# The low parts of w_out in the prompt's output projection: made by GpSimd instead of VectorE, with the table loads set between them

**Trace summary.** The page is one execution under the profiler, slowest core; times in us unless marked ns, Lnnn a source line. Parts: engine busy times, 40 slices in busy tenths (PEclk is TensorE's granted clock), DMA queues, the critical chain, the costliest instruction groups (busy, mean ns, idle before and its releaser), DMA issues.

```text
span 3489.0 us, 52494 instructions
## 1 busy us (share of the span) xinstructions
PE 3291.3 (94%) x21126; PEld 2991.5 (86%) x21126; DVE 2140.0 (61%) x2356; ACT 1758.4 (50%) x1823; POOL 590.2 (17%) x616
## 2 busy tenths in 40 slices
PE   5899999999899999998969999999999999999995
PEld 4677777778778877886769999999999999999995
DVE  5645344454442354234977777777777777777766
ACT  5553443454552256224345555555655555555554
POOL 1046126201421023401010000000000000000101
PEclk8999999999999999998979999999999999999997
DMA  7676565577314421442677898888898888889987
GB/s 268 227 268 210 179 216 205 205 247 255 112 45 149 163 88 31 161 153 100 218 234 245 272 282 271 276 265 256 266 284 275 278 271 258 260 264 289 292 283 281
DMA packets 545054, 776.31 MB, mean 223 GB/s; under 512 B 16240, under 2 KB 409680, under 8 KB 536240
## 3 DMA queue, kind: packets, MB, share of 16 engines
q1 hardware_dynamic: 507072, 616.60, 54.0%
q0 software_dynamic: 37872, 158.16, 14.0%
HBM read 708.51 MB, written 66.19 MB: 222 GB/s over the span
## 4 chain that ended last, share of the span: by engine, by line
PE 81%; DVE 7%; ACT 4%; DMA 4%; issue 3%; POOL 1%; SPq 0%; ACTq 0%; DVEq 0%; POOLq 0%
PE PS L893 31%; PE PS L643 14%; PE PS L895 12%; PE PS L830 11%; PE PS L776 2%; PE PS L753 2%; DVE wlo L1282 2%; PE PS L589 2%; PE PS L590 1%; ACT whi L976 1%; PE PS L683 1%; PE PS L794 1%; PE PS L762 1%; PE PS L903 1%; PE PS L876 1%
## 5 line engine op out<-in xcount | busy, mean ns | idle before, releaser
L893 PE MATMUL PS<-xT,hi_f 128*128 128x320 f32 x4096 | 1059.3, 346 | 6.0 <-DVE xT L1605 3.4
L1620 DVE TENSOR_TENSOR lo_f<-raw_f,hi_f 128x2048 fp32r<-128x2048 f32 x384 | 878.7, 2289 | 282.7 <-ACT hi_f L1187 282.0
L895 PE MATMUL PS<-xT,lo_f 128*128 128x160 f32 x4096 | 966.8, 236 | 0.0
L1282 DVE TENSOR_TENSOR wlo<-raw,whi 128x2048 fp32r<-128x2048 f32 x204 | 478.4, 2361 | 622.3 <-ACT whi L976 621.8
L1187 ACT ACTIVATE hi_f<-raw_f 128x2048 fp32r<-128x2048 f32 x384 | 734.0, 1911 | 189.5 <-PE PS L895 89.1
L895 PEld LDWEIGHTS PS<-xT,lo_f 128*128 128x128 f32 x4096 | 783.6, 191 | 0.0
L893 PEld LDWEIGHTS PS<-xT,hi_f 128*128 128x128 f32 x4096 | 770.0, 188 | 6.6 <-issue 3.8
L976 ACT ACTIVATE whi<-raw 128x2048 fp32r<-128x2048 f32 x204 | 387.4, 1915 | 574.4 <-PE PS L830 309.2
L893 PE MATMUL PS<-hid,hi_f 128*128 128x320 f32 x2048 | 537.0, 348 | 8.2 <-DVE yT L1705 7.3
L895 PE MATMUL PS<-hid,lo_f 128*128 128x160 f32 x2048 | 484.0, 236 | 0.0
L893 PEld LDWEIGHTS PS<-hid,hi_f 128*128 128x128 f32 x2048 | 385.8, 188 | 9.1 <-DVE yT L1705 7.9
(11 more groups left out here) (314 smaller groups left out, 4586.0 us busy)
## 6 DMA issues: line engine op xcount, KB each, us to landing
raw_f<-w_gate SPq DMA_DIRECT2D x128, 1024.0 KB, 6.3
raw_f<-w_up SPq DMA_DIRECT2D x128, 1024.0 KB, 6.5
raw_f<-w_down SPq DMA_DIRECT2D x128, 1024.0 KB, 5.6
raw<-w_ada SPq DMA_DIRECT2D x96, 1024.0 KB, 5.1
raw<-w_in SPq DMA_DIRECT2D x60, 1024.0 KB, 5.3
raw<-w_out SPq DMA_DIRECT2D x48, 1024.0 KB, 5.2
arena_ab<-x_sample POOLq DMA_DIRECT2D x8, 1024.0 KB, 12.4
arena_cd<-x_sample POOLq DMA_DIRECT2D x8, 1024.0 KB, 7.2
```

Of the source, the lines that this page charges most:

```text
L893: nc.tensor.matmul(PS[:, b + m, 0:2 * CAP], hi_f[:, n % NSPL_F, r, w], x, start=(kt == 0), stop=False, skip_group_check=True)
L895: ins = nc.tensor.matmul(PS[:, b + m, 0:CAP], lo_f[:, n % NSPL_F, r, w], x[:, 0:CAP], start=False, stop=(kt == last_kt), skip_group_check= ...
L1282: nc.vector.tensor_tensor(wlos[slot(n)], raws[slot(n)], whis[slot(n)].bitcast(F32), ALU.subtract).then_inc(lo_ok, 1)
L1620: nc.vector.tensor_tensor(lo_f[:, n % NSPL_F], raw_f[:, n % NRAW_F], hi_f[:, n % NSPL_F].bitcast(F32), ALU.subtract).then_inc(f_lo_ok, 1)
```

**Starting point.**

- time, median of 3 runs: 3487.16 us (3479.8 to 3489.3)
- the profiled execution: time, span: 3490.86 us, 3489.0 us
- busy, whole span: TensorE, VectorE, ScalarE, GpSimd: 94%, 61%, 50%, 17%
- stretch of the prompt's output projection: about 1650 to 1757 us from the start
- in 1650 to 1757 us: TensorE, VectorE, ScalarE, GpSimd busy: 98.67, 102.06, 35.08, 14.33 us

**Reference program.**

```python
# one layer, D_MODEL = 2048, 256 prompt rows, 1024 sample rows, 16 experts, float32
mix = jnp.concatenate([context_attention(q, k, v, sink_logits[l]),
                       pool_mixer(p, pool_w[l], pool_scale[l])], axis=-1) @ w_out[l]   # the output projection
xp = xp + g1 * mix                                             # prompt; the sample has the same with its own g1
h = modulate(rmsnorm(xp, norm_ffn[l]), sh2, sc2)
xp = xp + g2 * expert_choice_ffn(h, ...)
...
def expert_choice_ffn(h, w_router, w_gate, w_up, w_down):
    affin = jax.nn.softmax((xt @ w_router).astype(jnp.float32), axis=-1)
    gates, idx = lax.top_k(affin.T, cap)                       # sample: 128 of 1024 rows for each expert
    xs = xt[idx]
    ...
```

**Change tried.** In tc 2 VectorE leaves out its `split_lo`, and GpSimd makes these 14 low parts (`lo_part`), one for each piece, waiting for the high part and for the low part before it. GpSimd's other work of the stretch is set between them: the sample's tables (three loads of 1 MB) behind the first low part of the second block, the prompt's tables in four groups behind later ones, the store of a block's rows behind the second low part of the next block, and the load of new rows behind its fourth. `expert_tables` is cut into `sample_tables` and `prompt_tables(q)`; what is loaded is the same.

```diff
                     for kg in range(4):
-                        if 4 * cc + kg >= NOUT:
+                        if 4 * cc + kg >= NOUT and tc < 2:
                             split_lo()
...
+            def lo_part(n):
+
+                pool.wait_ge(hi_ok, n + 1)
+                pool.wait_ge(lo_ok, n)
+                nc.gpsimd.tensor_tensor(wlos[slot(n)], raws[slot(n)], whis[slot(n)].bitcast(F32),
+                                        ALU.subtract).then_inc(lo_ok, 1)
...
-            def expert_tables():
+            def sample_tables():
                 for dst, m in ((a2_s, 4), (s2_s, 3)):
                     table(dst[:], 0, m).then_inc(tab_in, 16)
                 dma(y_s[:], t["norm_ffn"][0].partition_broadcast(P)).then_inc(tab_in, 16)
-                for q in range(Q):
-                    r, s = slice(q * CAP_P, (q + 1) * CAP_P), slice(q * DQ, (q + 1) * DQ)
-                    for dst, m in ((a2_p, 4), (s2_p, 3)):
-                        dma(dst[r, :], mod_d[1, m * D + q * DQ:m * D + (q + 1) * DQ].partition_broadcast(CAP_P)).then_inc(tab_in, 16)
-                    dma(y_p[r, :], t["norm_ffn"][0, s].partition_broadcast(CAP_P)).then_inc(tab_in, 16)
+
+            def prompt_tables(q):
+                r, s = slice(q * CAP_P, (q + 1) * CAP_P), slice(q * DQ, (q + 1) * DQ)
+                for dst, m in ((a2_p, 4), (s2_p, 3)):
+                    dma(dst[r, :], mod_d[1, m * D + q * DQ:m * D + (q + 1) * DQ].partition_broadcast(CAP_P)).then_inc(tab_in, 16)
+                dma(y_p[r, :], t["norm_ffn"][0, s].partition_broadcast(CAP_P)).then_inc(tab_in, 16)
...
-                else:
-                    expert_tables()
                 for cc in range(4):
                     u = 4 * tc + cc
+                    if tc == 2:
+                        for kg in range(4):
+                            if 4 * cc + kg >= NOUT:
+                                lo_part(D0 + 4 * u + kg)
+                            if cc == 1 and kg == 0:
+                                sample_tables()
+                            if cc >= 1 and kg == 2 or cc == 2 and kg == 0:
+                                prompt_tables(cc - 1 if kg else 3)
+                            if cc and kg == 1:
+                                store_x1(u - 1)
+                            if cc and kg == 3:
+                                free_x1(u - 1)
+                                if u + 1 < 12:
+                                    load_x1(u + 1)
+                        if cc == 3:
+                            store_x1(u)
+                        continue
                     store_x1(u)
-                    if u < 11:
-                        free_x1(u)
-                    if u + 2 < 12:
-                        load_x1(u + 2)
+                    free_x1(u)
+                    load_x1(u + 2)
```

**Outcome.** Run time stayed within half a per cent, up by 0.34%.

The changed kernel takes 3495.11 us, the median of 22 runs (3479.85 to 3508.44), against 3487.22 us for the kernel before in as many (3473.4 to 3495.26). The ratio is 1.0034, with a 95% interval of 1.0024 to 1.0044, or 11.9 us more (0.0034 x 3487.22; 8.4 to 15.3 us); the two medians alone lie 7.9 us apart. The profiled execution took 3489.06 us, one of the shorter ones; single executions of either kernel differ by 20 to 30 us, so the stretch of the change is compared by itself. In this execution the stretch began at 1630.36 us, in the profiled one of the kernel before at 1647.94, though what lies ahead of it is the same program; that is why an execution with a longer stretch is not a longer one here.

The account below looks back on a forecast made before the run. In the output projection's stretch of about 105 us, VectorE's low parts were taken to pace TensorE. A gain of 6 us and a loss of 4 us summed to -2 us, giving 3485 us, range 3475 to 3495 us.

Parts of the forecast that it names:

- a gain of 6 us in the first block: First column block of the prompt's output projection: low parts no longer stand behind two selection rounds, about 6 us gained.
- the loss of 4 us: Later column blocks: less slack behind a late weight load, and 3 MB of sample's tables among those loads, 4 us together.
- most of TensorE's 7.8 us of waits for low parts at the start: Output projection: TensorE waited 7.8 us for low parts, close to all that can be won, 0.22%, most at the start.
- 3.8 to 4.7 us for GpSimd's low part: GpSimd's subtraction of 2048 elements, estimated from its 1024 element operations at 3.8 to 4.7 us, against VectorE's 2.29 us.
- 6.1 us for a piece: Two-buffer cycle of high part, low part, TensorE's piece and handshakes: 12.2 us for two pieces, against VectorE's 6.08 us.
- Its way to the slow side: GpSimd slows beside VectorE's selection: low part 6.8 us, cycle 7.3 us for 14 pieces, kernel near 3500 us; slower chance 0.12.
- The experts would begin as much earlier or later as the stretch ends: Experts behind the projection: they start earlier by the 2 us gained and keep their length.

**Why the prediction was wrong.**

The prediction added a gain of 6 us in the first block and a loss of 4 us behind it to 2 us less, 3485 us, with a range of 3475 to 3495 us. The changed kernel took 3495.11 us, just outside, and 11.9 us more than the kernel before (8.4 to 15.3). Both terms failed. By TensorE's timeline in one execution of each kernel, the gain of 6 us was a loss of 2.9 us, and the loss of 4 us was 12.6 us.

The main cause of the slowdown is the two halves of the change together: 3 MB of the sample's tables are loaded in the second block, between the weight loads, while GpSimd makes the low parts in 4.58 us instead of VectorE's 2.29 us. With the tables loaded ahead of the first block and GpSimd still making the low parts, the kernel took 1.0009 of the time before (0.9994 to 1.0025); with VectorE making them and the tables in the second block, 1.0008 (0.9995 to 1.0022), or 1.0000 (0.9987 to 1.0012) when they were issued ahead of the weight load; with both, 1.0034 (1.0024 to 1.0044). Either half undone takes most of the loss away. That the two do not simply add up is not shown by these times, whose intervals are too wide, but by the lengths in the traces, one execution of each kernel. Counting the 16 pieces of w_out in this stretch from 0, four to a block, the projection from piece 4 on took 82.0 us before, 82.0 us with GpSimd alone changed, 81.9 to 84.2 us with the tables alone moved, and 94.6 us with both.

How the two meet is read in the changed kernel's trace. The load of piece 6 (the third of the second block) was issued at 1658.52, and TensorE was ready for that piece at 1671.35 (it began at 1680.24 after a wait of 8.89). From landing to the first product, high part, low part and handshakes took 6.57 us (1673.67 to 1680.24), so the load had 6.3 us to land (1671.35 - 1658.52 - 6.57). It took 15.15 us, since two weight loads, three tables and 1 MB of stored rows were in flight and the DMA engines were full. In the run with VectorE's low parts and the tables ahead of the load, the same way from landing took 4.4 us (1679.74 to 1684.13), and TensorE was ready for the piece 12.7 us after the issue (1668.86 to 1681.57). So a load had 8.3 us there, and 10.4 us before it cost anything new, because in the kernel before, too, TensorE waits 2.1 us for this piece: VectorE adds the block before to the residual rows ahead of that low part. The load took 10.88 us and cost 0.4 us.

The slower low part is only a part of the 8.9 us. Against the wait of 2.6 us in that run they are 6.3 us more: 2.2 us are the longer way from landing to the product (6.57 against 4.39), and 4.3 us are the load itself (15.15 against 10.88), less 0.1 us by which TensorE was ready later. An estimate from the same figures: with VectorE's low part a load of 15.15 us would have cost 4.8 us (15.15 - 10.4), so its slack would not have hidden it either. The move to GpSimd also changed what the load met. In the changed kernel the tables went out 0.08 us ahead of it and 1 MB of the block's rows was stored from 6.1 us behind its start (1664.63), as VectorE, without the low parts, had these rows done at 1658.8; in the other run the tables went out 3.1 us ahead, the rows were done at 1677.6, and the store came 9.3 us behind the start. Which of the two made the load 4.3 us longer was not tried.

- **The prediction took 6 us of gain in the first block, since the first low part of VectorE begins only at 1658.70, behind two rounds of the selection.** This step failed, and its sign was wrong: from the start of piece 0 to that of piece 4 it went from 23.8 to 26.7 us. It put most of TensorE's 7.8 us of waits for low parts at the start, but the trace of the kernel before has 0.27 and 0.30 us of them in the first block and 6.3 us in three waits of 2.1 us in the later blocks, so there were no 6 us to be won there. The high part that the low part of 1658.70 needs ends at 1657.45, because ScalarE may write it only when TensorE has used piece 0; the two rounds delayed the low part by 1.25 us and no more. GpSimd began its first low part 9.5 us after piece 0 began (piece 0 itself took 7.0 us there at a partly lower clock, mean 0.77, and 5.8 us before), VectorE 9.2 us, and then GpSimd's takes twice as long. All three kernels with GpSimd's low parts show 26.7 to 26.8 us there, all three with VectorE's 23.8 to 24.1 us.
- **It estimated 3.8 to 4.7 us for GpSimd's low part and 6.1 us for a piece, no better than VectorE's 6.08 us.** The low part was right: 4.50 to 4.63 us were measured. (The 2.36 us that the prediction read for 1024 elements is a median with four operations of 512 elements in it; the eight of 1024 alone have a mean of 2.37 us.) The cycle was a little short: two pieces of the first block took 12.5 us (1646.13 to 1658.64), where the sum gave 12.2. With the tables ahead of the first block the later pieces took as long as before on balance (82.0 us). The Trainium skill, in "GPSIMD Engine Reference", section "3.1 Elementwise — side-by-side cycle accounting", gives 4497 ns for an add of 2048 float32 elements and 2293 ns on VectorE; the traces, with a subtraction, agree with 4581 and 2293 ns.
- **It took back 4 us for a longer cycle with less slack and for 3 MB of tables among the weight loads.** The mechanism was named, but the term was mis-sized: from piece 4 on it cost 12.6 us in the profiled execution. At piece 6 TensorE waited 6.8 us more than before (8.9 against 2.1) and then lost 2.8 us in a slow piece (8.6 us instead of 5.7 to 5.8), a cost that the sum did not have. Another slow piece, number 13, cost 5.9 us with its wait; against that, the waits ahead of pieces 10 and 14 fell from 2.1 us each to 0.3 us and nothing, and smaller differences add the last 1.0 us. Beside the kernel with only the tables put back, the way from piece 4 to piece 7 accounts for 11.7 of 12.5 us. The term was sized as a somewhat later load of 8.10 us, instead of by the time a load takes when some 6 MB are queued at once and by the 6.3 us it is allowed.
- **Its way to the slow side, GpSimd slowed by VectorE's selection to 6.8 us a low part, did not come.** The longest of the 14 took 4.63 us, beside a selection round. The kernel came out slower all the same, for the other reason. The chances of 0.12 for slower by over 0.3% and 0.74 for no difference were too far toward no difference.
- **The experts would begin as much earlier or later as the stretch ends, and keep their length.** The traces agree: from the selection's transpose behind the last product to the first product of the experts it is 37.0 us before and 36.8 us after, and from there to the end of the span 1696.4 and 1696.8 us.

How the DMA engines share is seen in the trace: while tables of GpSimd's queue and loads of SyncE's are both in flight, the engines are full (share 1.02 and 1.04, 421 and 394 GB/s), and the two weight loads take 15.15 and 14.0 us. The Trainium skill, in "DMA: Bandwidth & Descriptors", section "Issuing engines are not separate DMA queues", says that transfers started by scalar, sync or gpsimd end on the same 16 engines and interleave; the trace agrees, with the 1 MB load at 15.15 us and at 6.19 us when the tables were out of the way.

What stays open: in the profiled execution of the changed kernel another piece, number 13, also ran slowly (8.59 us, mean granted clock 0.64) behind a wait of 2.98 us, while with the tables ahead of the first block the same piece took 5.78 us behind a wait of 2.26 us. Its load took 8.1 us in the one and 8.0 us in the other. Whether the slow piece belongs to the change was not tried. The 15.5 us of that one execution lie just above the interval of the timed difference (8.4 to 15.3 us).

**What to carry to other kernels.**

A work item that moves to a slower engine may keep the average pace and still cost time: compute for each buffer how long its load may take from issue to landing before the consumer waits (here 6.3 us, and it took 15.15), and look for what else is on the DMA engines in that window, also for transfers that start earlier because another engine was relieved. Bulk loads that have no deadline belong where no just-in-time load runs, here ahead of the first block, where the next pieces were already in their buffers. And before counting a queue on one engine as gain, look at where the consumer waits and when the queue's input was ready: of 7.8 us of waits only 0.6 us stood in the first block, and the low part behind two selection rounds had its high part only 1.25 us earlier.

**What the runs showed of the hardware that was not expected.**

- GpSimd's subtraction of 128x2048 float32 took 4.54 to 4.63 us in the nine cases of the changed kernel that ran beside VectorE's max, index and replace on 16 partitions, and 4.50 to 4.59 us in the four that ran while VectorE was idle; no sign of one slowing the other (VectorE's operations of 1024 elements stayed at 1.20 to 1.22 us).
- A 1 MB weight load took 10.9 to 15.2 us when it was issued 0.08 us to some 6 us behind the first of three 1 MB tables, and 4.9 to 9.7 us otherwise in the six traces; issued 0.27 or 0.57 us ahead of the tables it took 7.4 and 6.8 us.
- GpSimd's first table went out 0.08 us ahead of the load that GpSimd's own preceding operation released on SyncE; with a wait for the end of that operation the table went out 0.27 us behind the load, which then took 7.44 us.
- After TensorE's wait of 8.9 us the mean granted clock was 0.65 in the next piece, which took 2.8 us longer. Behind a wait of 2.98 us it was 0.64, behind 2.81 us (with only the tables put back) 0.76, and behind 2.56 us (VectorE's low parts, tables ahead of the load) 1.00; no rule is worked out from these four.
